# Heads of a hybrid encoder step: finer steps in one order for all engines, and two buffers for the state

**Profiler page.** The page is one execution under the profiler, slowest core; times in us unless marked ns, Lnnn a source line. Parts: engine busy times, 40 slices in busy tenths (PEclk is TensorE's granted clock), DMA queues, the critical chain, the costliest instruction groups (busy, mean ns, idle before and its releaser), DMA issues. The chain is left out here.

```text
span 3174.0 us, 40095 instructions
## 1 busy us (share of the span) xinstructions
PE 2804.9 (88%) x15405; PEld 2516.8 (79%) x15429; DVE 1156.2 (36%) x2044; ACT 948.0 (30%) x1657; POOL 819.6 (26%) x713
## 2 busy tenths in 40 slices
PE   4999899999999999999999747787788785799997
PEld 3999599798998989999999736666677663587875
DVE  7000100752909044070600154566665552204142
ACT  5111111313112121121211245555556542222221
POOL 6222022111111211211122212323312320355553
PEclk6999699999999989999999877988998995699998
DMA  3222222122121212212222321222122113446453
GB/s 127 64 72 63 42 62 66 55 65 65 59 75 45 68 49 65 81 49 67 66 65 70 110 84 40 78 78 70 28 67 70 56 42 85 169 153 228 159 179 126
DMA packets 301721, 259.04 MB, mean 82 GB/s; under 512 B 88232, under 2 KB 252176, under 8 KB 299152
## 3 DMA queue, kind: packets, MB, share of 16 engines
q1 hardware_dynamic: 291564, 212.35, 23.0%
q10 hardware_dynamic: 10048, 45.27, 3.5%
HBM read 192.25 MB, written 65.33 MB: 81 GB/s over the span
## 5 line engine op out<-in xcount | busy, mean ns | idle before, releaser
L394 PE MATMUL bank<-hH,wL 128*128 128x384 f32 (+1 forms) x2928 | 981.5, 335 | 14.9 <-POOL wL L311 14.9
L395 PE MATMUL bank<-hL,wH 128*128 128x384 f32 (+1 forms) x2928 | 979.9, 335 | 0.0
L396 PE MATMUL bank<-hH,wH 128*128 128x384 f32 (+1 forms) x2928 | 979.7, 335 | 0.0
L311 POOL TENSOR_TENSOR wL<-raw,wH 128x512 fp32r<-128x512 f32 x244 | 314.2, 1288 | 1388.7 <-ACT wH L328 1388.7
L394 PEld LDWEIGHTS bank<-hH,wL 128*128 128x128 f32 (+1 forms) x2928 | 549.8, 188 | 19.2 <-issue 18.5
L395 PEld LDWEIGHTS bank<-hL,wH 128*128 128x128 f32 (+1 forms) x2928 | 549.9, 188 | 0.8
L396 PEld LDWEIGHTS bank<-hH,wH 128*128 128x128 f32 (+1 forms) x2928 | 549.8, 188 | 0.7
L328 ACT ACTIVATE wH<-raw 128x512 fp32r<-128x512 f32 x244 | 154.2, 632 | 1018.9 <-PE bank L396 963.1
L1906 POOL TENSOR_TENSOR owL<-oraw,owH 128x2048 fp32r<-128x2048 f32 x48 | 225.5, 4700 | 267.7 <-ACT owH L1926 267.7
L506 DVE TENSOR_SCALAR score<-relued,w_idx 128x512 f32<-128x512 f32 (+3 forms) x10 | 7.8, 778 | 683.4 <-ACT relued L353 683.0
L1965 PE MATMUL ob<-owH,mL 128*128 128x512 f32 x576 | 227.0, 394 | 28.6 <-POOL owL L1906 28.6
(11 more groups left out here) (302 smaller groups left out, 3521.0 us busy)
## 6 DMA issues: line engine op xcount, KB each, us to landing
raw<-in_w_in SPq DMA_DIRECT2D x240, 256.0 KB, 2.8
oraw<-in_w_out SPq DMA_DIRECT2D x48, 1024.0 KB, 5.1
proj_scratch<-ptbuf ACTq DMA_DIRECT2D x60, 576.0 KB, 2.8
xc<-proj_scratch SPq DMA_DIRECT2D x8, 1536.0 KB, 7.6
mraw<-mix_scratch SPq DMA_DIRECT2D x12, 768.0 KB, 6.1
x<-in_x_prompt SPq DMA_DIRECT2D x8, 1024.0 KB, 4.9
out_y_prompt<-yv ACTq DMA_DIRECT2D x8, 1024.0 KB, 4.4
ox<-in_x_prompt SPq DMA_DIRECT2D x8, 768.0 KB, 6.8
```

What stands on the lines that cost most here:

```text
L311: pool.tensor_tensor(wL[c % 2][:, :, :], raw[c][:, :, :], wH[c % 2][:, :, :].bitcast(F32), ALU.subtract).then_inc(low_ready, 1)
L394: pe.matmul(o, low, hH[:, kk, tok], start=first, stop=False)
L395: pe.matmul(o, high, hL[:, kk, tok], start=False, stop=False)
L396: last = pe.matmul(o, high, hH[:, kk, tok], start=False, stop=end)
```

**Starting point.**

| | before |
|---|---|
| median of 3 runs | 3160.65 us |
| profiled execution | 3176.13 us, span 3174.0 us |
| PE busy | 2804.9 us (88%) |
| DVE busy | 1156.2 us (36%) |
| ACT busy | 948.0 us (30%) |
| POOL busy | 819.6 us (26%) |
| first and last product with S, at | 1958.8 and 2623.5 us of the span |

**Task.**

```python
def _gated_delta(q, k, v, g, beta, s0, chunk):
    ...
    a_mat = jnp.where(strict, jnp.einsum('bnhid,bnhjd->bnhij', kb, k) * decay, 0.0)
    m_mat = a_mat + jnp.eye(chunk, dtype=f32)
    rhs = jnp.concatenate([v * beta[..., None], kb * jnp.exp(gc)[..., None]], axis=-1)
    sol = lax.linalg.triangular_solve(m_mat, rhs, left_side=True, lower=True, unit_diagonal=True)
    u, w = sol[..., :DV], sol[..., DV:]
    ...
    def step(s, inp):
        u_n, w_n, qg_n, qk_n, kd_n, gl_n = inp
        v_new = u_n - jnp.einsum('bhcd,bhde->bhce', w_n, s)
        o = jnp.einsum('bhcd,bhde->bhce', qg_n, s) + jnp.einsum('bhij,bhje->bhie', qk_n, v_new)
        s = s * jnp.exp(gl_n)[..., None, None] + jnp.einsum('bhcd,bhce->bhde', kd_n, v_new)
        return s, o
...
    o_b, s_new = _gated_delta(q_b, k_b, v_b, g, beta, delta_state, min(CHUNK, T))
    o_b = _rmsnorm(o_b, gnorm_w) * jax.nn.silu(z_b.reshape(B, T, HEADS_B, DV_B).astype(jnp.float32))
```

**Patch.** The order of a turn is now a written list, `TURN`, of steps with their head's distance and their index, used for all turns. Steps are finer. `D_level` s, in which an engine did W of level step s and Z of step s-1, is now `D_level_w` and `D_level_z`; `D_last` is split in the same way, and `D_gram` into `D_decay` and `D_gram`. The product of the queries with the state, the product of the attention matrix with the new values, the copy on ACT and the sum on DVE move from `M_read` and `M_state` into a step of their own, `M_out`, behind `M_state`. `S` and `vn` have two buffers each. The update of the samples' state leaves `S_out` for two steps, `S_update`, and the output norm's work on DVE is three steps, `O_sum`, `O_norm` and `O_scale`, with other heads' steps between them. No instruction is added or taken away; waits change where the buffers do.

The core of the diff (the step order, the buffers, ACT's copy of a level, then parts of PE's and of DVE's functions):

```diff
-def iteration(i):
-
-    placed = []
-    if 0 <= i < H:
-        h = i
-        states = []
-        for t in range(NT):
-            states += [("M_read", h, t), ("M_state", h, t)]
-        sample = [(s, h, 0) for s in ("S_state", "S_turn", "S_new", "S_out")]
-        out = [("O_square", h, 0), ("O_norm", h, 0)] + [("O_out", h, g) for g in range(3)]
-        placed += spread(0.0, 0.42, states) + spread(0.42, 0.50, sample) + spread(0.50, 0.62, out)
-        placed += [(0.43, ("L_store_state", h, 0)), (0.51, ("L_store_sample", h, 0)), (0.63, ("L_store_mixb", h, 0))]
...
-        turns = [("D_keys", h, 0)] + [("D_turn", h, g) for g in range(5)]
-        grams = [("D_gram", h, p) for p in range(6)]
-        levels = [("D_level", h, s) for s in range(NS + 1)]
-        solves = [("D_solve", h, g) for g in range(5)]
-        placed += spread(0.0, 0.05, turns) + spread(0.05, 0.22, grams) + [(0.225, ("D_out", h, 0)), (0.24, ("D_base", h, 0)), (0.38, ("D_back", h, 0)), (0.57, ("S_keys", h, 0))]
-        placed += spread(0.56, 0.80, levels) + spread(0.80, 0.86, [("D_last", h, q) for q in range(3)]) + spread(0.88, 0.98, solves)
...
+TURN = [
+    ("A_logits", 1, 0), ("D_keys", 1, 0), ("M_read", 0, 0), ("A_bias", 1, 0), ("D_turn", 1, 0), ("A_exp", 1, 0), ("D_turn", 1, 1), ("A_norm", 1, 0),
+    ("M_state", 0, 0), ("D_turn", 1, 2), ("A_logits", 1, 1), ("N_pads", 2, 0), ("D_turn", 1, 3), ("A_turn_p", 1, 0), ("M_out", 0, 0),
+    ("D_turn", 1, 4), ("A_bias", 1, 1), ("N_tap", 2, 0), ("A_exp", 1, 1), ("D_decay", 1, 0), ("M_read", 0, 1), ("N_tap", 2, 1), ("A_values", 1, 0),
+    ("A_norm", 1, 1), ("N_tap", 2, 2), ("D_decay", 1, 1), ("A_gate", 1, 0), ("M_state", 0, 1), ("A_logits", 1, 2), ("A_turn_p", 1, 1),
+    ("D_gram", 1, 0), ("M_out", 0, 1), ("A_bias", 1, 2), ("N_conv", 2, 0), ("A_exp", 1, 2), ("D_decay", 1, 2), ("M_read", 0, 2), ("A_values", 1, 1),
+    ("A_norm", 1, 2), ("D_gram", 1, 1), ("A_gate", 1, 1), ("M_state", 0, 2), ("A_logits", 1, 3), ("N_conv", 2, 1), ("A_turn_p", 1, 2),
+    ("D_decay", 1, 3), ("M_out", 0, 2), ("A_bias", 1, 3), ("A_exp", 1, 3), ("D_gram", 1, 2), ("A_values", 1, 2), ("M_read", 0, 3), ("A_norm", 1, 3),
+    ("D_decay", 1, 4), ("A_gate", 1, 2), ("N_conv", 2, 2), ("M_state", 0, 3), ("A_logits", 1, 4), ("D_gram", 1, 3), ("A_turn_p", 1, 3),
+    ("M_out", 0, 3), ("A_bias", 1, 4), ("A_logits", 1, 5), ("D_gram", 1, 4), ("A_bias", 1, 5), ("M_read", 0, 4), ("N_conv", 2, 3), ("A_exp", 1, 4),
+    ("D_out", 1, 0), ("A_values", 1, 3), ("M_state", 0, 4), ("A_norm", 1, 4), ("D_base", 1, 0), ("A_gate", 1, 3), ("M_out", 0, 4),
+    ("A_logits", 1, 6), ("N_conv", 2, 4), ("M_read", 0, 5), ("A_turn_p", 1, 4), ("M_state", 0, 5), ("A_bias", 1, 6), ("L_za", 2, 0),
+    ("N_conv", 2, 5), ("M_out", 0, 5), ("A_logits", 1, 7), ("A_turn_p", 1, 5), ("M_read", 0, 6), ("A_bias", 1, 7), ("M_state", 0, 6),
+    ("N_conv", 2, 6), ("A_exp", 1, 5), ("M_out", 0, 6), ("A_values", 1, 4), ("M_read", 0, 7), ("D_back", 1, 0), ("A_norm", 1, 5), ("N_conv", 2, 7),
+    ("M_state", 0, 7), ("A_gate", 1, 4), ("M_out", 0, 7), ("A_logits", 1, 8), ("S_state", 0, 0), ("N_conv", 2, 8), ("L_store_state", 0, 0),
+    ("A_turn_p", 1, 6), ("S_turn", 0, 0), ("A_bias", 1, 8), ("S_new", 0, 0), ("N_silu", 2, 0), ("N_silu", 2, 1), ("S_out", 0, 0), ("A_logits", 1, 9),
+    ("O_silu", 0, 0), ("N_silu", 2, 2), ("S_update", 0, 0), ("A_turn_p", 1, 7), ("A_silu", 2, 0), ("S_update", 0, 1), ("A_bias", 1, 9),
+    ("O_square", 0, 0), ("L_store_sample", 0, 0), ("A_exp", 1, 6), ("L_x", 3, 0), ("O_sum", 0, 0), ("A_values", 1, 5), ("O_norm", 0, 0),
+    ("A_norm", 1, 6), ("O_scale", 0, 0), ("A_gate", 1, 5), ("D_level_w", 1, 0), ("S_keys", 1, 0), ("O_out", 0, 0), ("A_logits", 1, 10),
+    ("D_level_w", 1, 1), ("O_out", 0, 1), ("D_level_z", 1, 0), ("A_turn_p", 1, 8), ("O_out", 0, 2), ("D_level_w", 1, 2), ("A_bias", 1, 10),
+    ("D_level_z", 1, 1), ("N_tails", 2, 0), ("L_store_mixb", 0, 0), ("A_logits", 1, 11), ("D_level_w", 1, 3), ("A_turn_p", 1, 9), ("N_turn", 2, 0),
+    ("D_level_z", 1, 2), ("A_bias", 1, 11), ("N_turn", 2, 1), ("D_level_w", 1, 4), ("A_exp", 1, 7), ("N_turn", 2, 2), ("D_level_z", 1, 3),
+    ("A_values", 1, 6), ("L_state", 1, 0), ("L_store_tails", 2, 0), ("N_turn", 2, 3), ("D_level_w", 1, 5), ("A_norm", 1, 7), ("D_level_z", 1, 4),
+    ("N_turn", 2, 4), ("A_gate", 1, 6), ("D_level_w", 1, 6), ("N_turn", 2, 5), ("A_turn_p", 1, 10), ("D_level_z", 1, 5), ("L_zb", 1, 0),
+    ("N_turn", 2, 6), ("A_turn_p", 1, 11), ("D_level_w", 1, 7), ("N_turn", 2, 7), ("A_values", 1, 7), ("D_level_z", 1, 6), ("L_qa", 2, 0),
+    ("N_turn", 2, 8), ("A_gate", 1, 7), ("D_level_z", 1, 7), ("D_last_x", 1, 0), ("N_squares", 2, 0), ("D_last_x", 1, 1), ("L_store_mixa", 1, 0),
+    ("D_last_z", 1, 0), ("N_sum", 2, 0), ("D_last_z", 1, 1), ("N_sum", 2, 1), ("N_norms", 2, 0), ("D_solve", 1, 0), ("D_solve", 1, 1),
+    ("N_unit", 2, 0), ("D_solve", 1, 2), ("N_unit", 2, 1), ("D_solve", 1, 3), ("D_solve", 1, 4),
+]
...
 def whole_order():
+
     order = [("L_x", 0, 0)]
     for i in range(-2, H):
-        order += iteration(i)
+        order += [(name, i + ahead, k) for name, ahead, k in TURN if 0 <= i + ahead < H]
     return order
...
-        S = sbt("S", [P, P])
+        S = [sbt(f"S{i}", [P, P]) for i in range(2)]
         Ss = sbt("Ss", [P, DEC_B, P])
-        vn = sbt("vn", [P, P])
+        vn = [sbt(f"vn{i}", [P, P]) for i in range(2)]
...
-                def level(h, s):
-                    if s < NS:
-                        lo, hi = PAIRS5[LEVEL_STEPS[s][1]]
-                        wait(act, wt_done, h, s + 1)
-                        if s >= 2:
-                            wait(act, z_done, h, s - 1)
-                        else:
-                            wait(act, last_done, h - 1, 2)
-                        copy(WT[s % 2][:, 0:hi - lo, :], quad(w_bank(s))[:, 0:hi - lo, :]).then_inc(wt_ready.sem, 1)
-
-                def last_level(h, q):
-                    if q < 2:
-                        wait(act, x_done, h, q + 1)
-                        wait(act, z_done, h, NS)
-                        copy(WT[q][0:HALF, :, :].rearrange("p a c -> p (a c)"), big[0:HALF, D_BANK + 1 + q, 0:4 * HALF]).then_inc(x_ready.sem, 1)
+                def level_w(h, s):
+                    lo, hi = PAIRS5[LEVEL_STEPS[s][1]]
+                    wait(act, wt_done, h, s + 1)
+                    if s >= 2:
+                        wait(act, z_done, h, s - 1)
+                    else:
+                        wait(act, last_done, h - 1, 2)
+                    copy(WT[s % 2][:, 0:hi - lo, :], quad(w_bank(s))[:, 0:hi - lo, :]).then_inc(wt_ready.sem, 1)
...
+                def level_w(h, s):
+                    m, g = LEVEL_STEPS[s]
+                    lo, hi = PAIRS5[g]
+                    if s == 0:
+                        wait(pe, tu_in, h, 16 * BLOCKS)
+                        wait(pe, a_ready, h, 5)
+                    if m:
+                        wait(pe, tu_ready, h, LEVEL_STEPS.index((m - 1, g)) + 1)
+                    wait(pe, level_ready, h, 2 * m + g // 2 + 1)
+
+                    if s == 2:
+                        wait(pe, wt_ready, h, 1)
+                    if s >= 3:
+                        wait(pe, tu_ready, h, s - 2)
+                    for t in range(lo, hi):
+                        last = pe.matmul(quad(w_bank(s))[:, t - lo, :], Bm[m][:, t, :], TU[:, t, 1, :], start=True, stop=True)
+                    last.then_inc(wt_done.sem, 1)
+
+                def level_z(h, s):
+                    m, g = LEVEL_STEPS[s]
+                    lo, hi = PAIRS5[g]
+                    wait(pe, wt_ready, h, s + 1)
+                    if s == NS - 1:
+                        wait(pe, tu_ready, h, s - 1)
+                    for t in range(lo, hi):
+                        z = big[:, z_bank(s), (t - lo) * 2 * P:(t - lo + 1) * 2 * P]
+                        pe.matmul(z[:, 0:P], WT[s % 2][:, t - lo, :], TU[:, t, 0, :], start=True, stop=True)
+                        last = pe.matmul(z[:, P:2 * P], TU[:, t, 0, :], WT[s % 2][:, t - lo, :], start=True, stop=True)
+                    last.then_inc(z_done.sem, 1)
...
-                    pe.matmul(big[:, 0, 0:P], uw[:, t, 1, :], S[:, :], start=True, stop=True).then_inc(ws_done.sem, 1)
+                    pe.matmul(big[:, 0, 0:P], uw[:, t, 1, :], S[t % 2][:, :], start=True, stop=True).then_inc(ws_done.sem, 1)
+
+                def state(h, t):
+
+                    wait(pe, vn_ready, h, t + 1)
+                    pe.matmul(big[:, 0, P:2 * P], kd[h % 2][:, t, :], vn[t % 2][:, :], start=True, stop=True).then_inc(ds_done.sem, 1)
+
+                def state_out(h, t):
+                    wait(pe, vn_ready, h, t + 1)
                     if t:
                         wait(pe, o_ready, h, t)
-                    pe.matmul(big[:, 1, 0:P], qkT[:, q_slot(h), t, :], S[:, :], start=True, stop=True)
-
-                def state(h, t):
-
-                    wait(pe, vn_ready, h, t + 1)
```

(185 more changed lines are left out.)

44 lines of the change are left out of this document (1 added, 43 removed).

**Forecast.** No engine is full; waits between engines' steps bound the turn, PE fullest. PE's 18 to 20 us saving, about 12 after waits elsewhere, less 2 in the last turn, nets 10 to 12 us: 3149 us, range 3126 to 3168.

**Effect.** Change in run time: +0.48%.

| | before | after |
|---|---|---|
| median of 20 runs | 3175.07 us (3158.35 to 3184.45) | 3190.40 us (3167.36 to 3196.43) |
| ratio | | 1.0048, 95% interval 1.0034 to 1.0062 |
| profiled execution, its span | 3176.13 us, 3174.0 us | 3184.80 us, 3183.1 us |
| six full turns, from the first `vb` in them to the seventh | 570.75 us | 582.45 us |

The change made the kernel slower by about 15 us. The median of before in this table is of more runs than the one the prediction started from; the ratio put on that one gives 3176 us, which is outside the range too.

A forecast was written before the change was run, and what follows sets the result against it.

The forecast's parts named there:

- gain of 10 to 12 us: Whole kernel: about 12 us left of PE's saved waits, less 2 us lost in the last turn, giving 3149 us.
- the work stays the same: Whole kernel: the change leaves the work as it is, so only PE's waits can be won; no size given.
- attention's copies and sums: Steps keeping their places: some of PE's saved 18 to 20 us turns into waits there, leaving about 12 us.
- PE's wait for the scaled output: Scaled outputs, 39.0 us of waits in seven turns: level product ahead of the transposes wins 3 to 5 us.
- half of 16.2 us at the samples' update: Samples' state update waiting for the output sum: attention steps now in between win half, 8 us.
- a third of 21 us at new values and state: Waits of 12.7 and 8.7 us: output sum and copy leave the state chain, winning a third, 7 us.
- way to the slow side: Full turns: later sums and finer steps cost 0.4 us per 56 tiles, 22 us; 3175 us; slower by over 0.5%: 0.15.
- 18 to 20 us on PE: PE's waits in the full turns: total saving counted before some of it turns into waits elsewhere.
- the last turn: Nothing fills gaps there; new values held behind the output's sum cost 0.2 to 0.3 us per seven tiles, 2 us.

**Why the prediction was wrong.**

The prediction was a gain of 10 to 12 us; the kernel became slower by 15 us (ratio 1.0048). Two things went wrong. The slowdown has one cause, a collision between DVE and POOL at the start of each turn. And the predicted gain was not there to make up for it: without the collision the ratio is 1.0006 (0.9977 to 1.0034), where 0.996 had been predicted.

DVE's scaling of attention's first tile, which took 0.28 us, now starts 0.09 us behind POOL's product `vb` instead of 0.12 us ahead of it and takes 4.05 us, until that product and the clearing of `TU` behind it have ended. PE needs the scaled tile next and waits 4.7 us for it. The reason is the place of one step: the first read of the state now goes ahead of the first transposes of keys and queries, and delays the exponential by 0.2 us. With that one step put back in the changed kernel the scaling took 0.29 us and the kernel 3170.26 us, ratio 1.0006 to the kernel before; with that one step moved in the kernel before, all steps coarse, the ratio was 1.0050 (1.0018 to 1.0083); and with only POOL's clearing taken away from behind `vb`, the scaling took 2.10 us and the ratio was 1.0014 (0.9986 to 1.0042).

**That the work stays the same and so costs the same.** The prediction priced the change in PE's waits alone, with each duration on DVE and POOL taken as fixed; a DVE instruction held up by POOL had no term in its sum. This is the step that failed first, and the one that made the kernel slower. DVE durations in this kernel are not fixed while POOL runs: the copy of 128x72 elements at the turn's start took 4.06 us in the kernel before and 0.20 us where POOL was silent, in the kernel with the clearing moved. The row of 4.06 us was in the trace of before, with the POOL operations that end with it, and should have raised the question which DVE instruction would sit there when the order moves. The Trainium skill, page "SBUF — State Buffer", section "Who interferes with whom", says that DVE and GpSimd (POOL) share a second pair of ports, held for a whole instruction, and that `copy` and `tensor_scalar` can take a mode that needs it. The trace agrees: these two were held (4.06 and 4.05 us), while the update of the state, with one input in SBUF and one in PSUM, took 0.34 us in the midst of a `vb` of 2.14 us in the kernel with the read put back, as that section says of such an instruction.

**That a move has no price of its own.** Of attention's copies and sums the prediction said that they keep their places. But each list has its own neighbours: the first read of the state stood behind the first transposes and now stands ahead of them, and 0.2 us were enough. The prediction took no price for that.

**That PE's wait for the scaled output would shrink by 3 to 5 us of 39.** The level product was put ahead of the output's transposes, and the wait for the output shrank to 3.7 us, but 37.7 us of wait for the landing of the inverse blocks stand in front of the level product instead. In one turn of the kernel before the last copy of the inverse blocks was issued by 2394.5 us and the output's transposes started at 2397.47:

```profile
2393.60 0.94 SPq L1006 DMA_DIRECT2D TU<-base_w_scratch  x2
...
2397.47 1.12 PE L1395 MATMUL big<-ident,uw 128*128 128x128 f32 x4 [4.92 <-DVE uw L1536]
```

In the changed kernel with the read put back the last copy was issued by 2388.7 us and the level product, now ahead, started at 2390.07:

```profile
2388.24 0.45 SPq L975 DMA_DIRECT2D TU<-base_w_scratch  x1
...
2390.07 1.22 PE L1259 MATMUL big<-TU,Bm 128*128 128x128 f32 x4 [4.92 <-DMA TU<-base_w_scratch]
...
2391.98 1.12 PE L1362 MATMUL big<-ident,uw 128*128 128x128 f32 x4 [0.68 <-DVE uw L1506]
```

The landing takes about 1.4 us from the end of the last issue. By that estimate the inverse was there at 2395.9 us in the kernel before, 1.6 us ahead of the scaled output. Two chains end at nearly the same time, so a wait on one of them hides the other. The size counted for this move was about right all the same: with the level product put back behind the transposes, all else as in the changed kernel, the six turns took 5.2 us more, 587.6 against 582.5 us, in one execution of each.

**That half of 16.2 us at the samples' update and a third of 21 us at new values and state would be won.** The first was more than won: PE's wait of 16.2 us went altogether. The second is the step that made the gain fail. Over the six full turns PE waited 21.1 us before for new values and state together (12.4 and 8.7), and 31.6 us, all for new values, in the changed kernel with the read put back, where about 14 had been counted. The trace shows why. The product of the queries with the state used to stand between the read of the state and the product with the new values, and gave PE work while DVE made them. The change moved it behind both. One tile before, then the same tile of the changed kernel:

```profile
2372.41 0.39 PE L1351 MATMUL big<-S,uw 128*128 128x128 f32 x2
2372.70 0.49 PE L1354 MATMUL big<-S,qkT 128*128 128x128 f32 x2
2374.25 0.49 PE L1359 MATMUL big<-vn,kd 128*128 128x128 f32 x2 [1.06 <-DVE vn L1508]
```

```profile
2381.46 0.39 PE L1314 MATMUL big<-S,uw 128*128 128x128 f32 x2
2383.33 0.49 PE L1319 MATMUL big<-vn,kd 128*128 128x128 f32 x2 [1.48 <-DVE vn L1468]
2383.66 0.39 PE L1325 MATMUL big<-S,qkT 128*128 128x128 f32 x2
```

From the read to the product with the new values it is 1.84 us before and 1.87 us after, and the queries' product now comes on top. In this turn PE waited for new values in three of eight tiles before (0.84, 1.06 and 0.15 us) and in six after (1.04, 0.67, 0.35, 1.03, 1.48 and 0.41 us). The prediction's way to the slow side, new values held back over 56 tiles for 22 us, thus came true in part, but the trace shows another reason for it: PE has less work in the gap (the new list also puts fewer of PE's other steps into some of the gaps, as in the third tile). No run tested this step alone.

The six full turns of the profiled executions, with PE's time in them (idle is the length less the busy time):

| kernel | turns | PE busy | PE idle | granted clock |
|---|---|---|---|---|
| before | 570.8 us | 457.8 us | 113.0 us | 0.89 |
| changed | 582.5 us | 449.5 us | 133.0 us | 0.90 |
| changed, read put back | 565.4 us | 444.7 us | 120.7 us | 0.92 |

So of the predicted 18 to 20 us on PE nothing came through: freed of the collision PE still stands idle 7.8 us longer than before. That these turns are 5.3 us shorter than before comes from PE's busy time, 13.1 us less at a higher granted clock, in one execution of each; in the runs the change without the collision is worth nothing that can be measured, ratio 1.0006, and the interval leaves room for a small gain or loss. What holds the length of a turn then, the chain through the inverse or another, was not tested.

**That the last turn, with nothing between the state's steps, would lose 2 us.** This held in kind, the size was under half. In the changed kernel:

```profile
2624.50 0.29 DVE L1478 TENSOR_TENSOR uw<-uw,big 128x128 f32<-128x128 f32 x1 [0.50 <-ACT uw L1040]
2624.71 0.28 DVE L1468 TENSOR_TENSOR vn<-uw,big 128x128 f32<-128x128 f32 x1
```

The new values still start right behind the output's sum, and a tile takes 1.91 us (from 2622.80 to 2624.71) instead of 1.80 us, which is 0.11 us for each of seven tiles, 0.8 us, where 0.2 to 0.3 us a tile had been counted.

**What to carry to other kernels.**

Before a step is moved, list what POOL does near it and which DVE instruction comes next to each POOL instruction: a DVE row far longer than its elements explain, ending with a POOL row, was here an instruction held by POOL, and the question is who will stand in its place after the change. A wait of PE is worth only the distance to the next chain that ends there, which the profile shows when the inputs of the neighbouring step are timed as well. Work that is moved out of a chain may have been what filled PE's wait in it: ask what PE does in that gap afterwards. Where the order is by a list, a change meant to keep all places is compared neighbour by neighbour, and moved in parts that can be timed alone.

**What was not expected of the hardware.**

The DVE scaling that starts behind the first of two POOL instructions that follow each other waited for both: 4.05 to 4.07 us in all six turns with `vb` (2.11 us) and the clearing (2.02 us) back to back, 2.10 us with the clearing elsewhere. The copy of the pads did sometimes get in between them: in the kernel before it ended with `vb` after 2.12 us in one of six turns and took 4.06 us in the other five, and with the read put back it took 1.86 us in two of six turns and 3.80 or 3.81 us in the other four. What decides between the two was not found. A difference of 0.2 us in the start of one instruction of 0.28 us thus decided over 2 us or more of a turn: the six turns took 17 us less with the read put back than in the changed kernel.

The hold of the copy was not free either, before the change already: in that one turn of the kernel before the output's scale started 51.6 us after `vb`, and 53.0 to 53.6 us after it in the other five; with the read put back it was 52.3 us in the two turns with the short copy and 54.2 to 55.1 us in the other four. How much of this reaches the length of a turn was not tested.
